# Recurrence of a state-space layer: a block's fetches in three portions, the output weights in single parts

**Profile.** How to read it: one execution, slowest core, us unless ns; L and a number is a source line. 1 busy time by engine, 2 the same in 40 slices (tenths; PEclk the granted TensorE clock), 3 DMA queues, 4 the chain that set the end, 5 groups by cost and what they waited for, 6 DMA issues and landing times. The chain is left out here.

```text
span 1912.1 us, 30392 instructions
## 1 busy us (share of the span) xinstructions
PE 1722.9 (90%) x11692; PEld 987.4 (52%) x11692; DVE 1214.8 (64%) x2238; ACT 551.6 (29%) x1115; POOL 325.2 (17%) x340
## 2 busy tenths in 40 slices
PE   7999899999998998997689999998999776778977
PEld 4644454444445665443446666643444465665432
DVE  2025488898956666765886677659733346464388
ACT  0000472001114331111765555542121133343100
POOL 0101200000120001010013333310033302233120
PEclk9999999999998998998799999999999888897988
DMA  8415513230113315321654454552768477748401
GB/s 286 120 50 139 177 36 123 83 127 34 40 38 93 112 51 179 100 72 36 110 192 137 128 151 127 153 156 52 188 175 211 113 177 180 185 117 266 135 33 79
DMA packets 272766, 237.16 MB, mean 124 GB/s; under 512 B 131316, under 2 KB 228532, under 8 KB 272364
## 3 DMA queue, kind: packets, MB, share of 16 engines
q1 hardware_dynamic: 269364, 226.25, 41.1%
q0 software_dynamic: 3264, 9.02, 1.3%
HBM read 155.21 MB, written 84.53 MB: 125 GB/s over the span
## 5 line engine op out<-in xcount | busy, mean ns | idle before, releaser
L669 DVE TENSOR_SCALAR_CACHE_REDUCE ix_flags<-low,ix_cand 128x384 bf16<-128x384 f32 (+1 forms) x186 | 163.7, 943 | 12.2 <-DVE ix_cand L686 12.0
L276 PE MATMUL ei_ps<-ev_w,ev_xT 128*128 128x512 f32 x384 | 167.3, 598 | 4.0 <-DMA ev_w<-in_e_w_in 4.0
L586 PE MATMUL ix_ps<-ev_w,ev_xT 128*128 128x512 f32 x384 | 165.6, 593 | 0.0
L276 PEld LDWEIGHTS ei_ps<-ev_w,ev_xT 128*128 128x128 f32 x384 | 73.4, 192 | 95.9 <-issue 95.7
L1832 PE MATMUL ri_ps<-od_w,low 128*128 128x512 f32 x256 | 114.5, 607 | 6.7 <-ACT od_big L2036 6.1
L586 PEld LDWEIGHTS ix_ps<-ev_w,ev_xT 128*128 128x128 f32 x384 | 72.7, 190 | 91.0 <-issue 91.0
L1807 PE MATMUL ri_ps<-low,od_w 128*128 128x384 f32 (+1 forms) x384 | 116.8, 457 | 0.2 <-ACT od_big L1953 0.2
L1807 PE MATMUL ri_ps<-ri_xm,od_w 128*128 128x384 f32 (+1 forms) x384 | 115.0, 453 | 0.0
L1832 PE MATMUL ri_ps<-od_w,ri_xm 128*128 128x512 f32 x256 | 113.6, 598 | 0.0
L586 PE MATMUL ix_ps<-low,ev_xT 128*128 128x512 f32 x256 | 110.3, 593 | 0.0
L939 DVE CUSTOM_DVE_ANT_0 at_s<-at_pss,low 128x128 f32<-128x128 f32 (+7 forms) x64 | 48.4, 757 | 72.0 <-PE at_pss L831 70.7
(11 more groups left out here) (383 smaller groups left out, 3169.8 us busy)
## 6 DMA issues: line engine op xcount, KB each, us to landing
ev_w<-in_e_w_in SPq DMA_DIRECT2D x6, 2048.0 KB, 11.0
scratch_h<-ix_qiT SPq DMA_DIRECT2D x40, 256.0 KB
kz<-in_x_prompt SPq DMA_DIRECT2D x16, 512.0 KB, 5.7
od_w<-in_c_w_in SPq DMA_DIRECT2D x16, 512.0 KB
od_w<-in_c_w_in SPq DMA_DIRECT2D x4, 2048.0 KB
scratch_h<-ei_stage POOLq DMA_DIRECT2D x24, 256.0 KB, 2.3
ev_w<-scratch_h SPq DMA_DIRECT2D x3, 2048.0 KB, 18.7
go_uvg<-scratch_h SPq DMA_DIRECT2D x8, 768.0 KB
```

The costliest lines, as they stand in the source:

```text
L276: last = nc.tensor.matmul(ps[n % NB][0:rows(t), 0:cw], xT[:, kd, t * P:t * P + rows(t)], rhs, start=(kd == 0), stop=(kd == KD - 1))
L586: last = nc.tensor.matmul(ps[n % NB][:], xT[:, kd, t * P:(t + 1) * P], w_rest[s][:, kd], start=(kd == 0), stop=(kd == KD - 1))
L669: link(nc.vector.tensor_scalar(flags[:, at:at + x.shape[1]], x, s, 0.0, op, ALU.add, accum_out=cnt[:, j:j + 1]), wait=j == NTOP - 1)
```

**Starting point.**

- median of three runs: 1911.8 us
- profiled execution, its own time: 1914.18 us
- its span: 1912.1 us
- TensorE busy in the span: 1722.9 us (90%)
- VectorE busy: 1214.8 us (64%)
- ScalarE busy: 551.6 us (29%)
- DMA traffic: 237.16 MB, mean 124 GB/s
- DMA traffic from 1530 to 1750 us: 37.31 MB, mean 170 GB/s
- mean granted clock of TensorE: 0.949

**Task.**

```python
def step(S, inp):
    r_t, w_t, k_t, v_t, kk_t, a_t = inp
    sa = jnp.einsum('bhvk,bhk->bhv', S, -kk_t)
    S = S * w_t[:, :, None, :] + sa[..., None] * (kk_t * a_t)[:, :, None, :] + v_t[..., None] * k_t[:, :, None, :]
    return S, jnp.einsum('bhvk,bhk->bhv', S, r_t)
...
S_fin, out = lax.scan(step, wkv0.astype(F32), (tm(rh), tm(wh), tm(kh), tm(vh), tm(kk), tm(ah)))
...
out = (out + bonus.reshape(bsz, T, D)).astype(x.dtype) * jax.nn.silu(g)
return out @ w_out, S_fin.astype(wkv0.dtype), x[:, -1], v_first
```

**Modification.** SyncE no longer issues B, K, R, A, Tt and v of a block in one go: R and A now wait for the end of the hop in which B and K were issued, Tt and v for the end of the hop after it. The first half of the output weights, which was issued whole in block 4, goes out in four parts of 512 KB, one after the third hop of each of the blocks 3 to 6. The second half, issued whole once B and K were free, goes out as one part then, one after hop 30 and two after hop 31. The first two tiles of gated rows are fetched right behind the first of these parts, before the fetch of the last block's Gg and Ab. The number of bytes, the buffers and what the other engines do are as before.

```diff
-            def load_last():
-
-                load_g(BLOCKS - 1)
+            def first_sources():
+
                 sp.wait_ge(z_out[0], 32 * 3)
                 sp.wait_ge(o_mm, QP * (BLOCKS - 2))
                 for t in range(2):
                     out.load_src(sp, t)
 
-            def load_wo(i):
+            def load_wo(i, part):
                 by_half = g["c_w_out"].rearrange("(k e o d) n -> e o d k n", e=2, o=2, d=CL)
-                for o in range(2):
-                    for e in range(2):
-                        sp.dma_start(sh.wo[i][half(e), 4 * o:4 * o + 4], by_half[e, o][:, :, i * AW:(i + 1) * AW]).then_inc(wo_in, 16)
+                o, e = divmod(part, 2)
+                sp.dma_start(sh.wo[i][half(e), 4 * o:4 * o + 4], by_half[e, o][:, :, i * AW:(i + 1) * AW]).then_inc(wo_in, 16)
 
-            for m in range(BLOCKS):
+            for m in range(BLOCKS - 1):
                 if m + 2 < BLOCKS:
                     load_bk(m + 2)
+                    sp.wait_ge(o_mm, QP * m + 1)
                     load_ra(m + 2)
+                    sp.wait_ge(o_mm, QP * m + 2)
                     load_tv(m + 2)
-                if m == QUADS:
-                    load_wo(0)
-                if m == BLOCKS - 1:
-                    sp.wait_ge(i_mm, SETS * BLOCKS)
-                    load_wo(1)
-                    load_last()
                 if m >= 2:
                     store(m - 2)
-                if m and m < BLOCKS - 1:
+                if m:
                     load_g(m)
+                if m >= QUADS - 1:
+                    sp.wait_ge(o_mm, QP * m + 3)
+                    load_wo(0, m - QUADS + 1)
+            sp.wait_ge(i_mm, SETS * BLOCKS)
+            load_wo(1, 0)
+            first_sources()
+            sp.wait_ge(o_mm, HOPS - 2)
+            load_wo(1, 1)
+            load_g(BLOCKS - 1)
+            store(BLOCKS - 3)
+            sp.wait_ge(o_mm, HOPS - 1)
+            load_wo(1, 2)
+            load_wo(1, 3)
```

**Effect.** New time over old: 0.9947, so faster.

The changed kernel took 1899.44 us (median of 7 runs, 1895.58 to 1903.35), the kernel before 1910.42 us (7 runs, 1908.24 to 1912.57). The ratio is 0.9947, 95% interval 0.9934 to 0.9960: some 10 us faster, between 7.6 and 12.6.

What follows compares the result with a forecast made beforehand. No engine was taken to be full: the recurrence, a chain of small matmuls and copies, loses its time in pauses. From 1911.8 us, 14 for the bursts and 2 at the end were subtracted: about 1896 us, range 1875 to 1912.

Steps and rivals of the forecast that it cites:

- The main cause: In the recurrence, TensorE's instructions were taken to arrive late behind a block's 3 MB; six blocks lose about 57 us.
- The term for the bursts: In the six blocks behind which fetches are issued, cutting the 3 MB burst returns a quarter of 57 us, about 14 us.
- Three bursts of 1 MB with a hop between them: In each block's fetches, the change was to cut the burst of 3 MB into three, a hop apart.
- a burst of 2.5 MB: In the recurrence's blocks, Tt and v were to meet the store and Gg, Ab, making one long burst again.
- the term for the end: At the end, first gated rows fetched some 12 us earlier, their 7.01 us no longer before the transposes: about 2 us gained.
- the argument that had been put on the other side: At the end, weights issued after hop 31 hold up the output product about 5 us; part of 1917 us case; slower: 0.15.

**Why the prediction was right in direction and 6 us too large.**

It forecast 1896 us, 16 us faster; measured were 1899.4 us against 1910.4, some 10 us by the ratio.

**The main cause was named rightly, and is shown.** TensorE's small matmuls were held up because its instructions came late while the DMA engines worked off a block's 3 MB at once. Issuing the same 3 MB in portions, and changing nothing else, made the kernel 0.50% faster (0.34 to 0.67%), 9.5 us of 1906. With the burst left whole, the other half of the change (the weights in single parts and the new order at the end) gave nothing (ratio 1.0007, 0.9990 to 1.0025), and a whole burst moved by an estimated 1 to 3 us gave nothing either (1.0008). TensorE's pauses of over 1.2 us for which the profile names no releaser sum to 31.1 us before and to 24.4 and 23.1 us in the two other kernels with whole bursts, but to 14.2 us in the changed kernel, 17.6 with the portions alone and 18.0 with the portions and the old end (the second half of the weights issued whole behind the last chunk product), in one execution each. With nearly no fetches in the last blocks the pauses there fell from 15.5 us to 2.4 us.

The pauses are waits for TensorE's own instructions: its trace has 23802 records to the 93 packets of the instruction queue, 256 to a packet, and all 53 such pauses in seven traces lie whole multiples of 256 records apart, to within one. So where TensorE can pause is set by the instruction stream; whether it does, and for how long, depends on the transfers.

That instructions have a DMA queue of their own is to be read in this profile, 93 packets with 1.52 MB before, 16 KB each. The Trainium skill, "Runtime: NRT & Kernel Launch", section "Instruction fetch mechanics", says the same of the queue and the size, and that the cost of crossing from one such piece to the next is mostly hidden; the trace agrees with the first and, in this stretch, not with the second, at 31.1 us of pauses in 170.

**Why a shorter burst helps is shown only in part.** The share of time in which the DMA engines were full did not fall (0.74 and 0.73). The Trainium skill, "DMA: Bandwidth & Descriptors", section "Queues, rings and completion order", says that a DMA engine takes turns between its queues packet by packet. By that rule alone the length of a burst should not matter, only that share, and the measured pauses differ from it. The time is lost before a packet of instructions begins to move: from there to the end of the pause it is 2.3 to 3.0 us in all 53 pauses, whether they last 1.2 or 6.0 us. In the kernel before, the packet began to move 7.8 us after TensorE had begun the 256 records ahead at one of the two longest pauses, and after 3.0 us at most where no pause followed. What holds the packet back until then, no run here shows. Nor is the length of the burst told apart from its place: no run issues the whole burst as late as Tt and v go out now.

**The clock gave part of it back; how much, no run separates.** The granted clock before was 0.73 in the 5 us with most of a pause and 0.58 in the next 5 us, and 1.00 where TensorE ran undisturbed; its mean over 167 us of the recurrence rose from 0.87 to 0.93. The levels are 1.2 and 2.4 GHz.

**The term for the bursts was too large: 14 us, measured 9.5.** It took 18.2 us as the undisturbed time of a block, from 5 us with 141 matmuls, among the fastest of the trace, and so 57 us of loss, of which a quarter was to come back. The kernel whose last blocks fetched next to nothing took 26.4 and 25.2 us for two blocks and 44.1 us for the next two. So most of what the estimate called loss is there without the fetches. In the last four blocks, where the estimate had some 36 us of loss, taking the fetches away gave back 13.4 us against the one, unusually long, profiled execution of the kernel before, and 0.36% of the whole, 6.9 us, by ten runs.

**The bursts were cut otherwise than forecast.** Three bursts of 1 MB with a hop between them were expected. But the fetch of R, which waits for the end of a hop, followed that of B by only 1.1 to 2.7 us, so that B, K, R and A stayed one burst of 2 MB; only Tt and v stand apart, 6 to 8 us behind its beginning. Nor did the third portion meet the stores: a burst of 2.5 MB was expected from Tt, v, the store, Gg and Ab. In the blocks from the third on the store was issued some 4 to 6 us behind the last fetch of v, as at 1602.47 us behind 1596.48, since it waits for GpSimd's gating.

**The weights gave nothing that shows, and the term for the end had the wrong sign.** That 2 MB of output weights left block 4 was counted among the reasons for the 14 us, without a price of its own. With the portions and the old end, single parts gave a ratio of 0.9944 (0.9928 to 0.9960), whole halves 0.9950 (0.9933 to 0.9966). At the end two microseconds were to be gained because the first gated rows come earlier. They did come earlier, and the 7.01 us of that transfer left the chain of waits. But the argument that had been put on the other side came true beside it: the last two parts of the weights went out 2 us before the transposes, and TensorE stood 5.66 us before the product, until 0.09 us after the last part had landed. Behind the pause the granted clock was 0.50, and the first 16 matmuls took 10.17 us, at a mean granted clock of 0.70, instead of 7.03 at 1.00 with the old end. From the last chunk product to the end of the second product the new end takes 60.4 to 61.1 us in three traces, the old one 56.9 to 58.8: about 3 us lost. In the time of the whole kernel it doesn't stand out: the changed kernel with the old end had a ratio of 0.9944 to the kernel before, and with the new one 0.9947.

**What to carry to other kernels.**

When a stretch has many small instructions and its transfers come in long bursts, look in the timeline for pauses in the middle of a group that no semaphore divides, and for packets of the instruction queue within them. Count the engine's records from one such pause to the next: if they are multiples of the records to a packet, the engine waits for instructions. Then cut the bursts, which cost nothing here, where the operands weren't needed soon. A transfer taken off the end of a path has to be weighed with what is issued in its place: four parts of the weights for a product shouldn't be spread so far that the last is issued 2 us before the transposes that lead to its reader. For the time that a stretch could have, a run in which the suspected cost is left out is worth more than the fastest 5 us of a trace. And one execution of each kernel is little: in a stretch of some 100 us single executions of six kernels here lay between 95.0 and 109.1 us in an order that the whole times don't bear out.

**What the runs showed of the hardware that had not been expected.**

TensorE's waits for instructions fall on fixed places of its program, every 256 records of the trace, one packet of 16 KB; with the DMA engines full, the packet can begin to move as late as 7.8 us after TensorE has begun the 256 records ahead (kernel before), and TensorE goes on 2.3 to 3.0 us after the packet's beginning. A pause of TensorE costs more than its length: after the 5.66 us in which it stood before the output product, 16 matmuls took 10.17 us, against 7.03 us in the kernel where they followed the transposes at once. And a block's 3 MB in two bursts, 6 to 8 us between their beginnings, left 14.2 to 18.0 us of pauses in three kernels, where the same bytes in one burst left 23.1 to 31.1 us in three others.
